# Layer 1 of a two-layer trunk: attention scores as row-tiled products of 64 rows

## What was changed

Scores in two halves of 64 rows.

The key features are ordered by key group, so that group 0 lies on partitions 0 to 63 and group 1 on 64 to 127, and are kept once (`Kt`) with no zeros. The queries are written to DRAM as before and read back in two loads, one for each half of the partitions (for the first tile four, by heads in place of by tokens). Each score step makes four products of 64 rows and 256 columns; the products of the two halves use different banks. The order of the heads in the step, in the sinks and in the output's placement follows. The rotary rows of the keys are now at the start of each half, so the tables and the swapped copy fill 128 partitions, with ones and zeros elsewhere, and the swap is made in four transfers in place of two.

```diff
--- before.py
+++ after.py
...
@@ -375,13 +374,13 @@
     tq = sbuf(a1, "tq", [128, 2, 512], F32)
-    tk = sbuf(a1, "tk", [32, 2, 512], F32)
+    tk = sbuf(a1, "tk", [128, 2, 512], F32)
+    XP = sbuf(a1, "XP", [128, 512], F32)
+    vec = sbuf(a1, "vect", [128, NVEC], F32)
     rt = sbuf(a1, "rt", [128, 4, 512], F32)
...
     Kc = sbuf(a1, "Kc", [128, 512], F32)
-    vec = sbuf(a1, "vect", [128, NVEC], F32)
-    Kbd = sbuf(a1, "Kbd", [128, 2, 5, 2, 128], BF16)
-    XP = sbuf(a1, "XP", [32, 512], F32)
+    Kt = sbuf(a1, "Kt", [128, 2, 5, 128], BF16)
     vaug = sbuf(a1, "vaug", [128, 2, 5, 2, 65], BF16)
...
@@ -496,11 +495,10 @@
                 e.wait_ge(*sig["kb"].of(i - 1))
-            src = custom_ap(table_rows(0, 8, t0, n), [[0, 4], [TL, 8], [1, n]])
-            e.dma_start(out=tk[:, 0, 0:n], in_=src).then_inc(*sig["tk0"].inc(i))
-            for x in range(2):
-                src = custom_ap(table_rows(8 + 8 * x, 8, t0, n), [[0, 2], [TL, 8], [1, n]])
-                e.dma_start(out=tk[16 * x:16 * x + 16, 1, 0:n], in_=src).then_inc(*sig["tk1"].inc((i, x)))
+            for g, rows, reps in ((0, table_rows(0, 8, t0, n), 2), (1, table_rows(8, 16, t0, n), 1)):
+                src = custom_ap(rows, [[0, reps], [TL, 16 // reps], [1, n]])
+                for kv in range(2):
+                    e.dma_start(out=tk[64 * kv:64 * kv + 16, g, 0:n], in_=src).then_inc(*sig["tk%d" % g].inc((i, kv)))
 
...
@@ -539,6 +537,7 @@
                     e.wait_ge(*sig["tb%d" % g].of(0))
+                e.wait_ge(*sig["tkz"].of(2))
                 tables_k(-1)
...
@@ -579,9 +578,10 @@
                 e.wait_ge(*(mm.of(("op", 0, 32, 1)) if i < 0 else sig["kr"].of(i - 1)))
-                for x in range(2):
-                    e.dma_start(out=XP[16 * x:16 * x + 16, 0:n], in_=Kc[16 - 16 * x:32 - 16 * x, 0:n]).then_inc(
-                        *sig["xk%d" % x].inc(i))
+                for x in range(4):
+                    lo = 64 * (x // 2)
+                    e.dma_start(out=XP[lo + 8 * (x % 2):lo + 8 * (x % 2) + 8, 0:n],
+                                in_=Kc[lo + 8 - 8 * (x % 2):lo + 16 - 8 * (x % 2), 0:n]).then_inc(*sig["xk%d" % x].inc(i))
                 if i == 0:
...
@@ -590,20 +590,20 @@
                     if i >= 2:
-                        e.wait_ge(*sig["qr%d" % (i % 2)].of(i - 2))
+                        e.wait_ge(*sig["qr%d" % (i % 2)].of((i - 2, 1)))
                     if i == 2:
-                        e.wait_ge(*sig["qr2"].of(0))
+                        e.wait_ge(*sig["qr2"].of((0, 1)))
                     dst = custom_ap(q_d[i % 2, 16 * p], [[512, 8], [4096, 16], [1, 512]])
...
                     e.wait_ge(*(mm.of(("sc", 4 * (i - 2) + 3, 3)) if i >= 2 else mm.of(("op", 0, 32, 1))))
-                    if i == 0:
-                        e.dma_start(out=qT[:, 0, :, 0:128], in_=q_d[0, :, :, 0:128]).then_inc(*sig["qr0"].inc(0))
-                        e.dma_start(out=qT[:, 0, :, 128:512], in_=q_d[0, :, :, 128:512]).then_inc(*sig["qr2"].inc(0))
-                    else:
-                        e.dma_start(out=qT[:, i % 2, :, :], in_=q_d[i % 2]).then_inc(*sig["qr%d" % (i % 2)].inc(i))
+                    for c, nc_, name in ((0, 4, "qr0"), (4, 4, "qr2")) if i == 0 else ((0, 8, "qr%d" % (i % 2)),):
+                        for kv in range(2):
+                            src = custom_ap(q_d[i % 2, 8 * kv, c], [[16 * 4096, 8], [4096, 8], [1, 512 * nc_]])
+                            dst = qT[64 * kv:64 * kv + 64, i % 2, c:c + nc_, :].rearrange("p c t -> p (c t)")
+                            e.dma_start(out=dst, in_=src).then_inc(*sig[name].inc((i, kv)))
             if what == "pt":
...
@@ -778,17 +778,20 @@
                 t, st = divmod(i, 4)
-                if i == 1 and j == 0:
-                    e.wait_ge(*sig["qr2"].of(0))
+                if i == 0 and j == 2:
+                    e.wait_ge(*sig["qr2"].of((0, 1)))
                 if st == 0 and j == 0:
-                    e.wait_ge(*sig["qr%d" % (t % 2)].of(t))
+                    e.wait_ge(*sig["qr%d" % (t % 2)].of((t, 1)))
                     e.wait_ge(*(sig["kcy"].of((t - 1, 0)) if t else sig["kad"].of(-1)))
...
                 for c2 in range(2):
-                    r = e.matmul(out=ps[:, b + c2, :], lhsT=qT[:, t % 2, 2 * j + c2, 128 * st:128 * st + 128],
-                                 rhs=Kbd[:, t % 2, st:st + 2, :, :].rearrange("p a b t -> p (a b t)"), start=True, stop=True)
+                    for kv in range(2):
+                        half = slice(64 * kv, 64 * kv + 64)
+                        r = e.matmul(out=ps[:, b + kv, 256 * c2:256 * c2 + 256],
+                                     lhsT=qT[half, t % 2, 2 * j + c2, 128 * st:128 * st + 128],
+                                     rhs=Kt[half, t % 2, st:st + 2, :].rearrange("p a t -> p (a t)"), start=True, stop=True)
                 r.then_inc(*mm.inc(("sc", i, j)))
...
@@ -802,8 +805,8 @@
                     for kv in range(2):
-                        hh = 4 * (j % 2) + 2 * c2 + kv
-                        o = 128 * (2 * c2 + kv)
+                        hh = 4 * (j % 2) + 2 * kv + c2
+                        o = 128 * (2 * kv + c2)
                         e.matmul(out=ps[:, b, o:o + 65], lhsT=PF[:, u, hh, :], rhs=vaug[:, t % 2, st + 1, kv, :],
...
@@ -919,10 +922,8 @@
                     e.wait_ge(*sig["kcy"].of((i - 2, 0)))
-                for kv in range(2):
-                    dst = Kbd[:, 0, 0:1, kv, :] if i < 0 else Kbd[:, i % 2, 1:5, kv, :]
-                    act(dst, Kc[:, 0:128 * nb].rearrange("p (b t) -> p b t", b=nb), AF.Copy, scale=col(C_KV + kv)).then_inc(
-                        *sig["kad"].inc(i if kv else (i, "half")))
+                dst = Kt[:, 0, 0:1, :] if i < 0 else Kt[:, i % 2, 1:5, :]
+                e.copy(out=dst, in_=Kc[:, 0:128 * nb].rearrange("p (b t) -> p b t", b=nb)).then_inc(*sig["kad"].inc(i))
             if what == "qc":
...
@@ -942,11 +943,11 @@
                 b = bank_of[("sc", i, j)]
-                for c2 in range(2):
-                    for kv in range(2):
-                        hh = 4 * (j % 2) + 2 * c2 + kv
-                        r = act(P[:, i % 2, j // 2, hh, :], ps[:, b + c2, 128 * kv:128 * kv + 128], AF.Exp, scale=0.125,
-                                bias=nm[:, i % 2, 4 * j + 2 * c2 + kv:4 * j + 2 * c2 + kv + 1])
+                for kv in range(2):
+                    for c2 in range(2):
+                        hh = 4 * (j % 2) + 2 * kv + c2
+                        r = act(P[:, i % 2, j // 2, hh, :], ps[:, b + kv, 256 * c2:256 * c2 + 128], AF.Exp, scale=0.125,
+                                bias=nm[:, i % 2, 4 * j + 2 * kv + c2:4 * j + 2 * kv + c2 + 1])
                 r.then_inc(*sig["pexp"].inc((i, j)))
...
@@ -1155,8 +1156,8 @@
                     b = bank_of[("sc", i, j)]
-                    pair = ps[:, b:b + 2, :].rearrange("p c (a k t) -> p c a k t", a=2, k=2)
-                    old, new = pair[:, :, 0, :, :], pair[:, :, 1, :, :]
+                    pair = ps[:, b:b + 2, :].rearrange("p k (c a t) -> p k c a t", c=2, a=2)
+                    old, new = pair[:, :, :, 0, :], pair[:, :, :, 1, :]
                     e.wait_ge(*mm.of(("sc", i, j)))
...
@@ -1179,7 +1180,7 @@
 
-                    mx = ps[:, b, 256:260]
+                    mx = ps[:, b, 128:132]
                     e.tensor_reduce(out=mx, in_=old, axis=AX.X, op=ALU.max).then_inc(*sig["mx"].inc((i, j)))
...
@@ -1196,8 +1197,10 @@
                         e.wait_ge(*mm.of(("aT", m - 2)))
-                    tt(attn[:, m % 2, 256 * y:256 * y + 256].rearrange("p (h d) -> p h d", h=4), pv[:, :, 0:64],
-                       sm.unsqueeze(2).to_broadcast([128, 4, 64]), ALU.mult).then_inc(*sig["nrm"].inc(val))
+                    tt(attn[:, m % 2, 256 * y:256 * y + 256].rearrange("p (c k d) -> p k c d", c=2, k=2),
+                       ps[:, bank_of[("pv",) + val], :].rearrange("p (k c d) -> p k c d", k=2, c=2)[:, :, :, 0:64],
+                       sm.rearrange("p (k c) -> p k c", k=2).unsqueeze(3).to_broadcast([128, 2, 2, 64]),
+                       ALU.mult).then_inc(*sig["nrm"].inc(val))
             if what == "ga":
...
@@ -1310,6 +1313,11 @@
                         *sig["bmul"].inc(u))
+                if (i, b) == last_unit:
+                    e.wait_ge(*mm.of(("z",) + last_unit))
+                    e.memset(tk[:, 0, :], 1.0).then_inc(*sig["tkz"].inc(0))
+                    e.memset(tk[:, 1, :], 0.0).then_inc(*sig["tkz"].inc(1))
+                    e.memset(XP[:], 0.0).then_inc(*sig["tkz"].inc(2))
                 if i == LAST0 and 1 <= b <= 7:
...
@@ -1330,10 +1338,10 @@
                 e.wait_ge(*sig["kcp"].of(i))
-                e.wait_ge(*sig["tk0"].of(i))
-                for x in range(2):
+                e.wait_ge(*sig["tk0"].of((i, 1)))
+                for x in range(4):
                     e.wait_ge(*sig["xk%d" % x].of(i))
-                kr = Kc[0:32, 0:n]
+                kr = Kc[:, 0:n]
```

(15 more changed lines are left out.)

## What the kernel has to compute

```python
DM = 1024; BATCH = 4; SEQ = 8192
HEAD_DIM = 64; N_HEADS = 16; N_KV_HEADS = 2; GROUP = 8
WINDOW = 128; Q_BLOCK = 128; ROT_DIMS = 16

def partial_rotary(x, cos, sin):            # first 16 of the 64 dims of each head
    half = ROT_DIMS // 2
    x1, x2 = x[..., :half], x[..., half:ROT_DIMS]
    return jnp.concatenate([x1 * cos - x2 * sin, x2 * cos + x1 * sin, x[..., ROT_DIMS:]], axis=-1)

def sliding_window_gqa_sinks(q, k, v, sinks):
    qb = q.reshape(b, nb, Q_BLOCK, N_KV_HEADS, GROUP, HEAD_DIM)
    kb, vb = with_prev(k), with_prev(v)      # the block before and the block itself: 256 keys
    scores = jnp.einsum("bnqkgd,bnskd->bnkgqs", qb, kb) * HEAD_DIM ** -0.5
    scores = jnp.where(band_mask(nb), scores, -jnp.inf)
    m = jnp.maximum(jnp.max(scores, -1, keepdims=True), sink)
    p = jnp.exp(scores - m)
    p = p / (jnp.sum(p, -1, keepdims=True) + jnp.exp(sink - m))
    return jnp.einsum("bnkgqs,bnskd->bnqkgd", p, vb).reshape(b, s, 1024)

def odd_mixer(y, cos, sin, w_in, b_in, sinks, w_out, b_out):      # layer 1
    q, k, v, z = jnp.split(y @ w_in + b_in, [1024, 1152, 1280], axis=-1)
    attn = sliding_window_gqa_sinks(rot(q), rot(k), v, sinks)
    return (attn * jax.nn.silu(z)) @ w_out + b_out

def reference(...):
    h = x
    h = h + even_mixer(rms_norm(h, g0), ...)   # layer 0: pooling and short convolution, not touched
    h = h + odd_mixer(rms_norm(h, g1), ...)
    return rms_norm(h, final_norm_g)
```

## Where the time went without the edit

| | |
|---|---|
| time, median of 3 runs | 1554.38 us (1541.71 to 1555.77) |
| profiled execution | 1539.81 us, span of its slowest core 1538.3 us (cores 1526.3 to 1538.3) |
| granted TensorE clock, mean by core | 0.977 to 0.983 |
| busy share of the span: PE, DVE, ACT, POOL | 93%, 56%, 46%, 32% |
| chain that ended last: PE, DMA, DVE, issue, ACT | 74%, 8%, 5%, 5%, 3% |
| score products (L790) | 256, 81.0 us busy, mean 401 ns |
| first and last score product start | 1015.4 and 1507.3 us |

### Profiler output for the unedited kernel

One profiled execution on the slowest core, in us unless ns is written; L12 is line 12 of the kernel. 1 busy time (PEld: TensorE's weight loads), 2 busy tenths in 40 slices (PEclk: granted clock), 3 DMA queues, 4 the chain that ended last, 5 costly groups with the idle time before them and its releaser, 6 DMA issues.

```text
span 1538.3 us, 29747 instructions; the slowest of 8 cores (1526.3 to 1538.3 us)
## 1 busy us (share of the span) xinstructions
PE 1435.7 (93%) x8400; PEld 717.8 (47%) x8400; DVE 859.3 (56%) x1605; ACT 704.3 (46%) x1398; POOL 499.0 (32%) x879
## 2 busy tenths in 40 slices
PE   3999999999999999999999999878888999999874
PEld 2444444444444445646555444434444555455432
DVE  3345554554653653645555446246556777776775
ACT  4234343342442443433434323246555777677762
POOL 2421231231331331422323131133535445445334
PEclk9999999999999999999999999989899999999987
DMA  9995442441441442633342394379887666765632
GB/s 164 173 184 95 100 72 49 118 69 49 130 56 48 117 55 49 139 65 94 62 99 53 74 148 98 95 177 159 142 180 162 173 177 169 186 162 160 165 90 89
DMA packets 161575, 178.62 MB, mean 116 GB/s; under 512 B 115480, under 2 KB 125432, under 8 KB 157704
## 3 DMA queue, kind: packets, MB, share of 16 engines
q1 hardware_dynamic: 152776, 134.90, 34.7%
q0 software_dynamic: 8208, 41.42, 18.4%
q10 hardware_dynamic: 432, 0.41, 0.1%
HBM read 122.27 MB, written 67.78 MB: 124 GB/s over the span
## 4 chain that ended last, share of the span: by engine, by line
PE 74%; DMA 8%; DVE 5%; issue 5%; ACT 3%; POOL 2%; SPq 1%; DVEq 0%; ACTq 0%; POOLq 0%
PE ps L646 38%; PE ps L726 14%; PE ps L742 11%; PE ps L823 5%; PE ps L790 3%; DMA PF<-P 3%; DMA y1s<-wpl 2%; DMA out<-h 1%; DMA qT<-qd 1%; PE ps L653 1%; ACT P L830 1%; DMA qd<-qs 1%; ACT L830 1%; DVE SW L1068 1%; PE ps L807 1%
## 5 line engine op out<-in xcount | busy, mean ns | idle before, releaser
L646 PE MATMUL ps<-yT,we 128*128 128x512 bf16 (+1 forms) x3456 | 692.2, 362 | 0.0
L646 PEld LDWEIGHTS ps<-yT,we 128*128 128x128 bf16 x3456 | 337.6, 98 | 344.7 <-issue 4.5
L742 PE MATMUL ps<-yL,w 128*128 128x512 bf16 (+1 forms) x1096 | 253.2, 383 | 2.0 <-DVE y1s L970 1.5
L726 PE MATMUL ps<-wo,big 128*128 128x512 bf16 x1056 | 230.3, 379 | 5.0 <-DVE big L970 3.5
L830 ACT ACTIVATE P<-ps,nm 128x128 bf16<-128x128 f32 x512 | 145.2, 372 | 75.2 <-DVE nm L973 74.7
L970 DVE TENSOR_TENSOR h<-ps,h 128x512 f32<-128x512 f32 x130 | 89.3, 687 | 150.4 <-PE ps L726 136.5
L726 PEld LDWEIGHTS ps<-wo,big 128*128 128x128 bf16 x1056 | 102.9, 98 | 128.5 <-issue 7.5
L1311 POOL TENSOR_TENSOR big<-SW,SZ 128x512 bf16<-128x512 f32 (+1 forms) x72 | 94.8, 1316 | 208.5 <-DVE SW L970 208.5
L742 PEld LDWEIGHTS ps<-yL,w 128*128 128x128 bf16 x1096 | 104.4, 99 | 120.3 <-issue 10.3
L1068 DVE TENSOR_TENSOR_SCAN SW<-SU,wcar 128x512 f32<-128x512 f32 (+1 forms) x72 | 86.4, 1200 | 115.1 <-POOL SU L1294 94.4
L973 DVE SCALAR_TENSOR_TENSOR SZ<-SU,cstt,SZ 128x512 f32<-128x512 f32 (+1 forms) x144 | 101.8, 707 | 78.0 <-ACT SZ L830 66.1
(11 more groups left out here) (108 smaller groups left out, 1467.5 us busy)
## 6 DMA issues: line engine op xcount, KB each, us to landing
h<-x_ext SPq DMA_DIRECT2D x33, 512.0 KB, 6.6
h1d<-h SPq DMA_DIRECT2D x32, 512.0 KB, 2.9
h1d<-rowc POOLq DMA_DIRECT2D x32, 512.0 KB, 8.6
h<-h1d SPq DMA_DIRECT2D x32, 512.0 KB, 5.2
out<-h SPq DMA_DIRECT2D x32, 512.0 KB, 3.8
y1d<-y1s SPq DMA_DIRECT2D x33, 256.0 KB, 2.4
yL<-y1d SPq DMA_DIRECT2D x33, 256.0 KB, 4.4
we<-wB POOLq DMA_DIRECT2D x8, 1024.0 KB, 17.3
```

What stands on the lines that cost most here:

```text
L646: r = e.matmul(out=ps[:, b, 0:n], lhsT=wk[:, kc, :], rhs=src(kc), start=kc == 0, stop=kc == 7)
L726: r = e.matmul(out=ps[:, bk, :], lhsT=big[:, kc, 128 * st:128 * st + 128], rhs=wo[:, kc, 512 * nh:512 * nh + 512], start=o == 0, stop=o == 15)
L742: r = e.matmul(out=ps[:, b, 0:n], lhsT=wk[:, kc, :], rhs=src(kc), start=kc == 0, stop=kc == 7)
```

## Forecast, written ahead of the run

TensorE was taken as the bound between 1190 and 1430 us; 27 us saved against 32 us of shape changes, less some 6, with 1 us allowed for first queries, came to about nil: 1556 us, range 1530 to 1578.

## On the chip

Run time went up by 3.3%.

The changed kernel takes 1594.87 us (median of 7 runs, 1590.75 to 1630.54) against 1542.36 us for the kernel before in 7 runs of the same comparison. The ratio is 1.0334, with a 95% interval of 1.0285 to 1.0384: some 50 us slower. The prediction was 1556 us with an upper bound of 1578.

The account below looks back on a forecast made before the run.

Parts of the forecast that it names:

- the score step on TensorE: Layer 1, 128 score steps: 27 us saved by side-by-side halves against 32 us for shape changes, less some 6; net about nil.
- the first tile's load: First queries come as four heads for all tokens; TensorE waited 3.24 us for them, and 1 us more was allowed.
- two small ones a tile: Two more small transfers in each tile were said to delay nothing that ends last.
- the halves run side by side: Each score step on TensorE streams 512 columns instead of 1,024: about 0.21 us less, 27 us over 128 steps.
- a change of shape: TensorE going between products of 128 and 64 rows, twice a score step: 0.10 to 0.16 us each, 32 us in all.
- A row misread: Where TensorE waited before the score step anyway (33, 19 and 3 times of 128), entry costs little: some 6 us off.
- Off the path: Second key copy on ScalarE (half of 1.32 us a tile) and wider key rotation on GpSimd (1.25 us an operation, same length).
- The rival named for slower: On TensorE, halves serial or weight loads bare: 0.15 us more a step, 1574 us; slower by over 1% had chance 0.27.

## Afterwards

### Why the prediction was wrong

**The step that failed.** The prediction forecast 1556 us, practically no change from the 1554 us that it started from (the median of 3 runs; over 7 runs the kernel before takes 1542 us). It summed the score step on TensorE and put the query loads of tiles 1 to 7 at nothing, without a reason: of the queries it priced only the first tile's load, at 1 us, and of the added transfers only two small ones a tile, which it took to delay nothing. But each tile's query load stands between the last query store and the first score product of the tile, with little time to spare: before the change it took 4.8 to 6.6 us there, and TensorE waited 5.8 us for queries in all. After the change TensorE waits 54.0 us, in all 8 tiles. That is the main cause of the measured +3.3% (52 us), and it has two parts. The first tile, the one that was priced, is the small share: its wait grew from 3.2 to 5.6 us.

**Part one, the cut into two loads of 64 partitions: about 17 us.** The kernel before with nothing else changed but its 1 MB load cut in two halves of 64 partitions took 1557.5 us against 1541.0 (ratio 1.011, 1.0088 to 1.0131). The wait for queries grew from 5.8 to 23.1 us. The load of a tile is 128 packets of 8 KB in either form, and in either form up to 16 of them were under way at once, but one packet took about 600 ns in place of 309. From this an estimate: 128 packets, 16 at a time, take 4.8 us in place of 2.5, and 2.3 us at the seven borders between tiles are 16 us. That a packet takes longer is shown; why it does (each load reaches half of the partitions, and two loads run at once) was not tried and stays open.

**Part two, the shape of each load: 30 to 35 us.** Each load reads 8 groups of 8 rows, as the query stores were left as they are. The kernel before with these two loads and no other change took 1587.0 and 1590.0 us, nearly as much as the whole change. With 16 groups of 4 rows, the changed kernel took about 1560 us. The trace tells the mechanism: with 8 groups 8 packets of the load were under way at once, at every border and on every core, and with 16 groups up to 16, with the same time for one packet. Toward the end of a load with 8 groups the DMA engines were busy 0.53 of the time (119 GB/s), with 16 groups 0.97 (248 GB/s). There are 16 engines, and 16 packets at once is the most that any of these loads held over its middle; so half of the engines carry both loads of 8 groups. The estimate for it: 128 packets of 600 ns, 8 at a time, take 9.6 us in place of 4.8, at seven borders 34 us. The Trainium skill, page "DMA: Bandwidth & Descriptors", section "Why a DMA increments its semaphore by 16 and not by 1", states that a transfer is spread over the largest number of engines up to 16 that divides the slowest dimension of both of its patterns, as the instruction carries them, and over the lowest-numbered ones; for 8 groups that is 8 engines, the same 8 for both loads. The 8 packets under way with both loads in flight and the busy share of 0.53 agree. One run agrees only if its groups were merged before the issue, which nothing here shows: the one load of 128 partitions, written as 8 groups of 16 rows that lie one behind the other, had 16 packets under way and cost nothing (ratio 0.9999). Strided rows as such are ruled out as the cause of part two, as the 16 groups are strided too.

**The clock.** In the windows of a wait the granted clock falls to its lower level (0.54 of the 2.4 GHz in the mean of one such window, hence 1.2 GHz for most of it), after TensorE has stood idle for some us, and eight products behind the wait take 3.41 us in place of 1.73. By an estimate of 1.7 us for a border and seven borders that is 12 us. The busy time of TensorE says the same: it is 1448.5 us with the two loads and 1435.9 us with the same products behind one load of 128 partitions. TensorE's other waits in layer 1 became shorter, 32.4 us in place of 47.9. Together, 48 + 13 - 16 is 45 of the 50.5 us between the two profiled spans; the rest is not assigned.

**The step that held: the score step is worth nothing.** The prediction had the halves run side by side for 0.21 us a step, a change of shape (from products of 128 rows to products of 64, and back) at 0.10 to 0.16 us twice a step, and a net near nil. With both products of a pair on one half the four products took 0.54 us in place of 0.33, so side by side they are. The cost of the changes of shape can be read from starts: before, eight products of 512 columns start 1.72 us ahead of the score products and these 0.44 us ahead of the value products; after, it is 1.83 us and 0.32 us, of which 0.21 are columns. Each change of shape so costs 0.10 to 0.11 us, the low end of what was expected, and two of them stand against 0.21 us saved. The period of a score step with eight products is 2.40 us in both kernels, and the change with the one query load of before took 1541.0 us (one time), the same as before. The Trainium skill, page "TensorEngine Tiling (Array Packing)", section "Key Properties", says that a change of the tiling mode drains the engine; the 0.11 us at each of the two borders agree. They are no proof of it: at these borders the weight load (0.10 us) also starts at most 0.01 us ahead of its product, where it started 0.21 us ahead before, so the 0.11 us may be the emptying of the array or a weight load that nothing hides any more. No run separates the two.

**A row misread, without consequence.** The prediction took 6 us off the changes of shape for 55 score steps in which TensorE waited anyway. 33 of these waits are idle time of the weight loads, not of the products, which waited 22 times (24.5 us). The net of the score step came out near nil all the same, as a change of shape cost less than the estimate.

**Off the path, as predicted.** One copy of the keys in place of two, the rotation over 128 partitions, and more small transfers change nothing that can be seen: they are all in the run with the one query load that took 1541.0 us.

**The rival named for slower** (halves one after the other, or bare weight loads, 1574 us) isn't what happened either. It was looked for on TensorE, like the sum; the transfer that feeds TensorE was not asked about.

### What to carry to other kernels

When a layout change makes an operation cheaper, price every transfer that has to produce the new layout as carefully as the operation: read from the trace when its data are ready, when they are needed, and how long it takes now. Count the groups of rows that each side of a load falls into when they don't lie one behind the other; here 8 of them in place of 16 cost 30 to 35 us, and the cut in two loads of 64 partitions 17 us. Here row tiling for single steps between full-height products would have paid only if the columns it saves cost more than two changes of shape; 512 columns saved (0.21 us) was break-even.

### What the hardware showed that was not expected

- A load of 1 MB to 128 partitions landed in 4.8 to 6.6 us, cut in two loads of 64 partitions in 7.0 to 8.7 us after the second issue, and as two loads of 8 groups of 8 rows in 12.95 us (one border), with the same bytes and the same 8 KB rows.
- A packet of 8 KB took 309 ns in one load to 128 partitions and some 600 ns in two loads to 64 partitions each, with up to 16 under way at once in both. The DMA engines were 0.82 and 0.98 busy at 274 and 257 GB/s in two windows over the one load, and 0.92 busy at 186 GB/s over the two. A busy share near one says nothing on the rate.
- With the DRAM side in 8 groups of strided rows, 8 packets were under way at once, with 16 groups up to 16.
- A border between products of 128 and of 64 rows costs 0.10 to 0.11 us.
- Writing a pattern of 128 consecutive rows as 8 groups of 16 changed nothing (1542.1 us, ratio 0.9999).
